# The last chunk of the key input, GpSimd's copies and the turns of the queries, each put at another place around the query projection

### Which function is being tuned?

```python
kv = (rmsnorm(h, norm_kv) @ w_kv)          # keys and values, 3 groups, 8 heads of 64
q = (rmsnorm(h, norm_mix[l]) @ w_q[i])     # queries, 3 groups, 8 heads of 64
...
o_g, lse_g = dilated_branch(q[:, :, g], shared[g][0], shared[g][1], window, dil, slopes)
...
h = h + o.reshape(B, S, H_G * HEAD_DIM) @ w_o[i]
h = h + jnp.square(jax.nn.relu(rmsnorm(h, norm_mlp[l]) @ w_up[l])) @ w_down[l]
```

### What does the change do?

The last chunk of the key input is left out of the loop over the chunks. Its high parts are made by ScalarE at query step 5, its low parts by VectorE at query step 9. GpSimd waits for the last query panel instead of the first; it then copies the residual stream first and the strip after it. The spread moves from panel 8 to panel 10, and the first turn of the queries stands directly behind it; the second and third turns stand together after key panel 1, and group 1 takes the other half of `turn_banks`.

TensorE:

```diff
-SQUARES_AT, SPREAD_AT = 3, 8
+SQUARES_AT, SPREAD_AT = 3, 10
+LAST_HI_AT, LAST_LO_AT = 5, 9
...
                 pe.wait_ge(q_ready, g + 1)
-                if g:
-                    pe.wait_ge(qt_ready, g)
+                if g == 1:
+                    pe.wait_ge(rstd_taken, 3)
+                if g == 2:
+                    pe.wait_ge(qt_ready, 1)
                 for pair in range(PAIRS):
                     cols = slice(pair * P, (pair + 1) * P)
-                    mm = pe.transpose(turn_banks[:, cols], q_tok[:, g % 2, cols], idn[:, :])
+                    mm = pe.transpose(turn_banks[:, halves[g % 2]][:, cols], q_tok[:, g % 2, cols], idn[:, :])
...
                 if t == SPREAD_AT:
                     spread()
-                if g and q == 2:
-                    turn_queries(g - 1)
+                    turn_queries(0)
...
                 if t == 1:
-                    turn_queries(N_GROUPS - 1)
+                    turn_queries(1)
+                    turn_queries(2)
```

ScalarE:

```diff
+            def keys_hi(j):
+
+                window = h[:, j, 0:WINDOW]
+                gained(xkv_hi[:, j, 0:FAR], h[:, j, WINDOW:MAIN], GKV, j)
+                gained(in_strips(xkv_hi[:, j, Q0:Q0 + ZONE]), first_classes(window), GKV, j)
+                gained(in_twos(xkv_hi[:, j, Q0 + ZONE:]), other_classes(window), GKV, j).then_inc(xkvhi_done, 1)
...
-                    gained(xkv_hi[:, j, 0:FAR], h[:, j, WINDOW:MAIN], GKV, j)
-                    gained(in_strips(xkv_hi[:, j, Q0:Q0 + ZONE]), first_classes(window), GKV, j)
-                    gained(in_twos(xkv_hi[:, j, Q0 + ZONE:]), other_classes(window), GKV, j).then_inc(xkvhi_done, 1)
...
+                    if j < KC - 1:
+                        keys_hi(j)
...
-                turned = turn_banks[:, 0:HALF].rearrange("p (a q) -> p a q", q=ZONE)
+                half = g % 2 * HALF
+                turned = turn_banks[:, half:half + HALF].rearrange("p (a q) -> p a q", q=ZONE)
...
-                if g and q == 2:
-                    copy_queries(g - 1)
+                if t == SPREAD_AT:
+                    copy_queries(0)
+                if t == LAST_HI_AT:
+                    keys_hi(KC - 1)
...
                 if t == 1:
-                    copy_queries(N_GROUPS - 1)
+                    copy_queries(1)
+                    copy_queries(2)
```

VectorE, where `keys_lo` holds the wait for `xkvhi_done` and the three operations that stood in the loop:

```diff
+                    if j < KC - 1:
+                        keys_lo(j)
...
                 lo_part(Q_P0 + t + LOOK)
+                if t == LAST_LO_AT:
+                    keys_lo(KC - 1)
```

GpSimd:

```diff
-            pool.wait_ge(panel_done, Q_P0 + 1)
+            pool.wait_ge(panel_done, K_P0)
+            for j in range(KC):
+                pool.tensor_copy(in_strips(h_q[:, j, :]), first_classes(h[:, j, 0:WINDOW])).then_inc(hq_ready, 1)
             pool.wait_ge(xkv_ready, KC)
             for n, part in enumerate((xkv_hi, xkv_lo)):
                 pool.tensor_copy(third_strip[:, :, n, :], part[:, :, P:P + STRIP].bitcast(F32)).then_inc(strip_ready, 1)
-            for j in range(KC):
-                pool.tensor_copy(in_strips(h_q[:, j, :]), first_classes(h[:, j, 0:WINDOW])).then_inc(hq_ready, 1)
```

More of the change, by code:

```diff
@@ L866, in _ @@
                     act.wait_ge(h_ready, j + 1)
-                    window = h[:, j, 0:WINDOW]
-                    gained(in_strips(xq_hi[:, j, :]), first_classes(window), MIX1, j).then_inc(xqhi_done, 1)
-                    gained(xkv_hi[:, j, 0:FAR], h[:, j, WINDOW:MAIN], GKV, j)
-                    gained(in_strips(xkv_hi[:, j, Q0:Q0 + ZONE]), first_classes(window), GKV, j)
-                    gained(in_twos(xkv_hi[:, j, Q0 + ZONE:]), other_classes(window), GKV, j).then_inc(xkvhi_done, 1)
+                    gained(in_strips(xq_hi[:, j, :]), first_classes(h[:, j, 0:WINDOW]), MIX1, j).then_inc(xqhi_done, 1)
+                    if j < KC - 1:
+                        keys_hi(j)
             def copy_probs(n):
@@ L1039, in inverse_rms, with keys_lo @@
                 dve.sem_inc(rstd_taken, 1)
+            def keys_lo(j):
+                window, strips, others = h[:, j, 0:WINDOW], slice(Q0, Q0 + ZONE), slice(Q0 + ZONE, MAIN)
+                dve.wait_ge(xkvhi_done, j + 1)
+                gained_lo(xkv_lo[:, j, 0:FAR], h[:, j, WINDOW:MAIN], GKV, j, xkv_hi[:, j, 0:FAR])
+                gained_lo(in_strips(xkv_lo[:, j, strips]), first_classes(window), GKV, j,
+                          in_strips(xkv_hi[:, j, strips]))
+                gained_lo(in_twos(xkv_lo[:, j, others]), other_classes(window), GKV, j,
+                          in_twos(xkv_hi[:, j, others])).then_inc(xkv_ready, 1)
             def first_lo(p, half, hi_ready, done):
@@ L1147, in _ @@
                     dve.wait_ge(h_ready, j + 1)
-                    window = h[:, j, 0:WINDOW]
                     dve.wait_ge(xqhi_done, j + 1)
-                    gained_lo(in_strips(xq_lo[:, j, :]), first_classes(window), MIX1, j,
+                    gained_lo(in_strips(xq_lo[:, j, :]), first_classes(h[:, j, 0:WINDOW]), MIX1, j,
                               in_strips(xq_hi[:, j, :])).then_inc(xq_ready, 1)
[L1152 to L1158, removed]
+                    if j < KC - 1:
+                        keys_lo(j)
             def softmax_max(n):
```

### What does the profiler show before the change?

How to read it: one execution, slowest core, us unless ns; L and a number is a source line. 1 busy time by engine, 2 the same in 40 slices (tenths; PEclk the granted TensorE clock), 3 DMA queues, 4 the chain that set the end, 5 groups by cost and what they waited for, 6 DMA issues and landing times.

```text
span 578.2 us, 8798 instructions; the slowest of 8 cores (575.9 to 578.2 us)
## 1 busy us (share of the span) xinstructions
PE 565.1 (98%) x3432; PEld 526.8 (91%) x3432; DVE 404.5 (70%) x578; ACT 294.2 (51%) x415; POOL 48.4 (8%) x59
## 2 busy tenths in 40 slices
PE   6999999999999999999999999999999999999995
PEld 5899999999999999999999999979998887888884
DVE  3988656667686666666444444588778858999993
ACT  4623323224455555554333333375667658888871
POOL 4300000015200000000011111170000000000001
PEclk7899999999999999999999999999999999999998
DMA  7953333444444444444444444499966547999981
GB/s 212 341 200 134 118 109 114 135 125 154 155 142 153 150 150 147 145 146 154 152 153 156 153 150 145 147 260 332 336 187 186 179 141 219 317 346 332 322 288 36
DMA packets 31289, 108.74 MB, mean 188 GB/s; under 512 B 3600, under 2 KB 5136, under 8 KB 31248
## 3 DMA queue, kind: packets, MB, share of 16 engines
q1 hardware_dynamic: 31248, 108.19, 58.5%
HBM read 107.65 MB, written 0.52 MB: 187 GB/s over the span
## 4 chain that ended last, share of the span: by engine, by line
PE 95%; DVE 2%; DMA 1%; ACT 0%; SPq 0%; issue 0%; DVEq 0%; ACTq 0%
PE bank L472 21%; PE bank L473 21%; PE bank L476 21%; PE bank L481 7%; PE bank L483 7%; PE bank L482 7%; PE bank L652 2%; DMA w_raw<-weights 1%; DVE w_lo L1010 1%; PE bank L654 1%; PE score_banks L614 1%; PE bank L706 1%; PE turn_banks L626 1%; PE score_banks L472 1%; PE score_banks L476 1%; PE bank L674 1%
## 5 line engine op out<-in xcount | busy, mean ns | idle before, releaser
L1010 DVE TENSOR_TENSOR w_lo<-w_raw,w_hi 128x1024 fp32r<-128x1024 f32 x173 | 211.2, 1241 | 30.8 <-ACT w_hi L796 28.3
L796 ACT CAST w_hi<-w_raw 128x1024 fp32r<-128x1024 f32 x173 | 175.8, 1045 | 25.6 <-PE bank L476 19.4
L472 PE MATMUL bank<-xn_hi,w_hi 128*128 128x320 f32 (+1 forms) x432 | 140.4, 325 | 0.0
L473 PE MATMUL bank<-xn_hi,w_lo 128*128 128x320 f32 (+1 forms) x432 | 139.9, 324 | 0.0
L476 PE MATMUL bank<-xn_lo,w_hi 128*128 128x320 f32 (+1 forms) x432 | 139.8, 324 | 0.0
L473 PE MATMUL bank<-z_hi,w_lo 128*128 128x320 f32 x320 | 98.9, 309 | 0.0
L472 PE MATMUL bank<-z_hi,w_hi 128*128 128x320 f32 x320 | 98.9, 309 | 0.0
L476 PE MATMUL bank<-z_lo,w_hi 128*128 128x320 f32 x320 | 98.9, 309 | 0.0
L472 PEld LDWEIGHTS bank<-xn_hi,w_hi 128*128 128x128 f32 x432 | 81.1, 188 | 1.9 <-issue 0.2
L473 PEld LDWEIGHTS bank<-xn_hi,w_lo 128*128 128x128 f32 x432 | 81.1, 188 | 1.9 <-issue 0.2
L476 PEld LDWEIGHTS bank<-xn_lo,w_hi 128*128 128x128 f32 x432 | 81.2, 188 | 1.7
(11 more groups left out here) (203 smaller groups left out, 837.7 us busy)
## 6 DMA issues: line engine op xcount, KB each, us to landing
w_raw<-weights SPq DMA_DIRECT2D x173, 512.0 KB, 4.0
h_raw<-weights SPq DMA_DIRECT2D x15, 512.0 KB, 9.3
xq_raw<-weights SPq DMA_DIRECT2D x10, 512.0 KB, 9.8
h<-x_t SPq DMA_DIRECT2D x8, 224.0 KB, 8.1
w_raw<-weights SPq DMA_DIRECT2D x4, 256.0 KB, 8.6
gfin<-gain_final SPq DMA_DIRECT2D x1, 512.0 KB, 14.7
out_q<-final SPq DMA_DIRECT2D x2, 192.0 KB, 2.2
far_dist<-dist SPq DMA_DIRECT2D x1, 320.0 KB, 6.8
```

Source lines behind the costliest of these rows:

```text
L472: pe.matmul(out, w_hi[:, hi_slot(p), w], hi[:, k, cols], start=begins, stop=False)
L473: pe.matmul(out, panel_lo(p)[:, w], hi[:, k, cols], start=False, stop=False)
L796: act.copy(w_hi[:, hi_slot(p), :], panel_raw(p)).then_inc(hi_done, 1)
L1010: dve.tensor_tensor(panel_lo(p), panel_raw(p), w_hi[:, hi_slot(p), :].bitcast(F32), ALU.subtract).then_inc(lo_done, 1)
```

### How fast was the old version?

| what | before |
|---|---|
| time, median of 3 runs | 580.46 us (579.81 to 580.76) |
| profiled execution: its own time | 580.02 us |
| profiled execution: span of the slowest core | 578.2 us |
| spans of the eight cores | 575.9 to 578.2 us |
| TensorE, matmuls | 565.1 us, 98% of the span |
| VectorE | 404.5 us, 70% |
| ScalarE | 294.2 us, 51% |
| GpSimd | 48.4 us, 8% |
| share of TensorE in the chain that ended last | 95% |

### What was predicted before the run?

TensorE was taken to bound the stretch; 1.0 us won at the first turn's wait and two joins, less 0.4 us for GpSimd's copies, gave 0.6 us, from 580.46 to 579.8 us, range 578.8 to 580.9 us.

### What happened to the run time?

About level: a run takes 0.34% more time than it did.

The changed kernel takes 582.27 us (median of six runs, 581.34 to 582.47) against 580.08 us before (six runs, 579.52 to 580.76): a ratio of 1.0034, interval 1.0022 to 1.0045, 2.2 us slower. The ratios come from the same runs, but differ from the quotients of these medians by up to 0.0008. The profiled execution took 582.4 us; its cores span 577.2 to 580.6 us, where before it was 575.9 to 578.2 us.

What follows compares the result with a forecast made beforehand.

Steps and rivals of the forecast that it cites:

- the wait of 0.78 us ahead of the first turn: TensorE's query projection: idle until VectorE's query tile; the turn put four panels later, behind the spread, should save 0.78 us.
- two joined runs of small matmuls: TensorE: spread with first turn, and the two last turns, each become one run; 0.1 us saved at each join.
- GpSimd's put-off copies and the late key chunk: Key input needed only in first key panel's second half, copies at h-area loads and value projection; room for both.
- the allowance for GpSimd's copies: Ahead of the sorted sums: splits begin about 0.9 us earlier, overlap both copies, sums 0.5 us late; 0.4 us allowed.
- 0.23 us of room: Before the change, GpSimd's last copy ends at 380.57 us and the sorted sums of squares begin at 380.80 us.
- idle time of TensorE was priced at its length alone: At the sorted sums: a start 0.5 us late was counted as 0.4 us lost, taken from 1.0 us won.
- The case for slower that the prediction named: Splits hold up all three copies, put-off copies slow VectorE's key work, scores wait: 2 us lost, 581.5 us; slower 0.12.

### Why was the prediction wrong?

The prediction was 579.8 us, 0.6 us faster; the kernel takes 582.27 us against 580.08 us, 2.2 us slower. The main cause is the key chunk's put-off: added alone to the kernel before, it gave 582.16 us, the whole loss. It works in two steps. With the key chunk away, VectorE's weight splits (the subtractions that make the low parts of the weights) begin earlier and hold up the three GpSimd copies that the sorted sums of squares need: TensorE stands idle for 1.26 us and passes the sums 1.55 us later. After that idle time its clock falls from 2.4 to 1.2 GHz (granted clock 0.50) on five of the eight cores in the profiled execution, which costs 1.6 to 3.2 us on each of them. The rest of the change gives 1.09 us back. On a core that keeps its clock the sum is +0.46 us; with 1.6 us of slow clock it is 2.06 us, and 2.19 us were measured.

- The prediction said that the wait of 0.78 us ahead of the first turn would go and that two joined runs of small matmuls would save 0.1 us each, 1.0 us together. The size was right: the stretch with the turns got 1.09 us shorter, and with the key chunk put back into the loop and the rest of the change kept the kernel took 578.93 us against 580.11 us. What removed the wait is not shown to be the later place of the turn, as the prediction had it. With the key chunk back the query tile, for which the turn waits, was ready 10.36 us after the first query product (at 385.93 us), where before it was ready after 11.57 us and the old place of the turn came after 10.85 us. So the later start of GpSimd's other copies, which no longer run beside the splits ahead of that tile, may have been enough.
- That GpSimd's put-off copies and the late key chunk would find room was right. The loads into the `h` area did wait, and transfers nearly stopped: in 395 to 405 us the DMA share on core 3 fell from 0.99 to 0.06. But from 405 us on it was 0.92 and then 0.99, and the kernel with the key chunk back, whose copies wait for the same panel, was faster than before.
- The first step that failed is the allowance for GpSimd's copies. The prediction named the right place, but let only one more copy grow to 1.29 us, took 0.23 us of room from that, and allowed 0.4 us. In fact all three copies were held up: 3.82 us instead of 2.27 us, 1.55 us more. TensorE began the sums 1.44 us later and took 0.11 us longer over them (on core 1, which kept its clock), so the term was 1.15 us too small and the room was only about 0.1 us: in the changed kernel 0.11 us passed between the last copy's end and the sums. Two signs were in the trace of before. The first copy started at 378.40 us, and splits that begin 0.9 us before 379.03 us are there ahead of it. And a copy of 1.29 us beside one of 0.55 us, equal in size, said that a copy beside splits lasts about as long as a split; the four splits beside the three copies then took 5.11 us, 1.28 us each, and three times that is 3.83 us. Undisturbed the copies took 0.24, 0.41 and 0.30 us, so the figures of before were already stretched.
- The step that failed outright is that idle time of TensorE was priced at its length alone: the prediction had nothing on the clock. Six matmuls in the place of the idle time, with the sums just as late, kept the clock at 1.00 on all cores and gave 580.53 us. So of the 2.2 us, 1.2 us (by the ratios to before, 1.0034 and 1.0013) to 1.7 us (by the medians) is the clock, where the traces give 1.59 us on core 0, and the rest is what the lateness costs beyond the gain. The two steps, 1.15 us and some 1.6 us, make up the distance between 0.6 us won and 2.2 us lost.
- The case for slower that the prediction named had the first half of the cause, all three copies held up, but put the loss on VectorE's key work and the scores. No wait of TensorE for the scores appeared. That its 581.5 us lies nearer to the measured time than the forecast is luck.

The Trainium skill bears on both causes. Its page "SBUF — State Buffer", section "Who interferes with whom", says that a VectorE instruction with two inputs in SBUF contends with a GpSimd instruction that reads SBUF, and that the pair of ports which the two engines share is an exclusive lock. The traces agree: the split has two such inputs, copies of 64 and of 128 elements beside it took 1.11 and 1.42 us, near the 1.16 us of one split (4.63 us for four), against 0.24 and 0.41 us without it, and four splits beside the three copies took 5.11 us.

On the clock, the Trainium skill's page "TensorE: Matmul & The Clock Gate", section "What's actually happening", says that the clock is gated by how busy TensorE has been lately. The runs agree: granted clocks of 0.50 with the gap, 1.00 on all eight cores with the same stretch filled.

### What carries over to other kernels?

Before work is moved off VectorE, ask what starts earlier in its place and which GpSimd instruction it then meets: here a chunk of 0.96 us had kept long two-input operations away from most of three short copies with hardly any room behind them. Where a GpSimd copy stands beside unbroken two-input VectorE operations, count it as one such operation, however small it is: here copies of 64 and 128 elements took 1.11 to 1.42 us beside splits of 1.28 us. Price a new idle stretch of TensorE on the critical path with a possible fall of its clock behind it, on the slowest of all cores; a wait that can't be avoided can be filled with matmuls that nobody reads, which was worth 1.2 to 1.7 us here.

### What did the runs show of the hardware that was not expected?

- Two gaps of similar kind had different ends: 0.78 us ahead of the first turn (before) left the clock at 1.00 on all eight cores, 1.26 us ahead of ten one-column matmuls brought it down on five of eight in one execution and, with the key chunk put off alone, on seven of eight. Why some cores kept it was not tried, nor which of the differences between the two gaps counts.
- The fall lasted unequally: core 3 lost 3.19 us, core 0 1.59 us, in the same execution after the same gap. Nor did it come at once: on core 0 the gap ended at 381.32 us, the granted clock was still 1.00 from 382 to 383 us, and 0.50 from 384 to 387 us.
- GpSimd and VectorE both pay when they meet: three copies grew from 0.95 to 3.82 us, and four splits from 4.63 to 5.11 us. Longer copies show it too: two GpSimd copies of 512 elements took 2.88 us beside splits in the kernel before, and 1.17 us beside no split in the changed kernel.
